# Decay exponents of a chunked scan: triangle as stationary operand, masked exponents as moving operand in two parts

### What does this kernel compute?

```python
def segsum(a):
    n = a.shape[-1]
    a_rep = jnp.broadcast_to(a[..., :, None], a.shape + (n,))
    a_rep = jnp.where(jnp.tril(jnp.ones((n, n), bool), -1), a_rep, 0.0)
    seg = jnp.cumsum(a_rep, axis=-2)
    return jnp.where(jnp.tril(jnp.ones((n, n), bool), 0), seg, -jnp.inf)
...
    a_cum = jnp.cumsum(a_dt, axis=-1)
    decay_mat = jnp.exp(segsum(a_dt))
    cb = jnp.einsum('bclgn,bcsgn->bgcls', cm, bm)
    y_diag = jnp.einsum('bgecls,bcsgep->bclgep', cb[:, :, None] * decay_mat, xdt)
```

### What was edited?

A triangle is now the stationary operand for all steps, in fp32r. The moving operand is the step's exponents times the other triangle, for four heads side by side (512 columns), in two parts: VectorE makes the high part from the rounded exponents, ScalarE the low part, one 128-column activation a head. Two matmuls a step add both parts into the bank, in place of four f32 matmuls. The exponents are split once, in the set-up.

```diff
@@ -123,6 +123,8 @@
         gates = sb("gates", [P, NT, 48], c=ph1)
         dt_all = sb("dt_all", [P, NT, SH], c=ph1)
         adt = sb("adt", [P, NT, SH], c=ph1)
+        adtr = sb("adtr", [P, 2, NT, SH], F32R, ph1)
+        gtr = sb("strict_gt_r", [P, P], F32R, ph1)
         dec = sb("dec", [P, 3, NT, SH], c=ph1)
         drow = sb("drow", [P, 3, SH], c=ph1)
         kcT = sb("kcT", [P, G, 32], c=ph1)
@@ -178,17 +180,18 @@
         piece_b = sb("piece_b", [P, 2 * WID], c=ph1)
         piece_c = sb("piece_c", [P, R * T], c=ph1)
         piece_d = sb("piece_d", [P, 3 * T], c=ph1)
-        piece_e = sb("piece_e", [P, 9 * T], c=ph1)
+        piece_e = sb("piece_e", [P, 7 * T], c=ph1)
+        piece_f = sb("piece_f", [P, 4 * T], F32R, ph1)

         def cols_e(k, n=1):
             return piece_e[:, T * k:T * (k + n)]

         tokn = cols_e(0, 6).rearrange("p (e i n) -> p e i n", e=6, i=NT)
-        full = [cols_e(6 + i) for i in range(2)]
-        amask = [cols_e(i).rearrange("p (h n) -> p h n", h=4) for i in range(2)]
-        Ldec = [cols_e(2 + i).rearrange("p (h n) -> p h n", h=4) for i in range(2)]
-        state = cols_e(4, 3).rearrange("p (c t) -> p c t", c=3)
-        stc = cols_e(7, 2).rearrange("p (c t) -> p c t", c=2)
+        full = [cols_e(6), junk[:, :]]
+        amask = [piece_f[:, 2 * T * i:2 * T * (i + 1)].rearrange("p (a h n) -> p a h n", a=2, h=4) for i in range(2)]
+        Ldec = [cols_e(i).rearrange("p (h n) -> p h n", h=4) for i in range(2)]
+        state = cols_e(2, 3).rearrange("p (c t) -> p c t", c=3)
+        stc = cols_e(5, 2).rearrange("p (c t) -> p c t", c=2)
         pT = piece_d[:, 0:WID]
         yoff = piece_d[:, :].rearrange("p (c t) -> p c t", c=3)
         sneg = [piece_a[:, WID * i:WID * (i + 1)] for i in range(2)]
@@ -249,8 +252,8 @@
         y_ready = sem("y_ready")
         o_stored, z_stored = [sem("o_stored0"), sem("o_stored1")], sem("z_stored")
         conv_done, xc_ready = sem("conv_done"), sem("xc_ready")
-        am_ready, seg_fill, seg_exp, m_ready, ymm = (sem(n) for n in (
-            "am_ready", "seg_fill", "seg_exp", "m_ready", "ymm"))
+        am_lo, am_ready, seg_fill, seg_exp, m_ready, ymm = (sem(n) for n in (
+            "am_lo", "am_ready", "seg_fill", "seg_exp", "m_ready", "ymm"))
         xdt_ready, state_ready, yz_ready, ysq_done, yn_rstd, yn_ready = (sem(n) for n in (
             "xdt_ready", "state_ready", "yz_ready", "ysq_done", "yn_rstd", "yn_ready"))
         bar = [sem("phase1_over"), sem("phase2_over"), sem("pre_over")]
@@ -697,9 +700,11 @@
                     pe.wait_ge(am_ready, g * 8 + (k + 1))
                     if k >= 2:
                         pe.wait_ge(seg_exp, g * 8 + (k - 1))
-                    for h in range(4):
-                        ins = nc.tensor.matmul((s1, s2)[k % 2][:, P * h:P * (h + 1)], amask[k % 2][:, h, :],
-                                               tri_le[:, :], start=True, stop=True)
+                    pe.wait_ge(am_lo, g * 8 + (k + 1))
+                    for a in range(2):
+                        ins = nc.tensor.matmul((s1, s2)[k % 2][:, :], gtr[:, :],
+                                               amask[k % 2][:, a, :, :].rearrange("p h n -> p (h n)"),
+                                               start=a == 0, stop=a == 1)
                     ins.then_inc(seg_fill, 1)

                 for q in range(2):
@@ -1020,7 +1025,19 @@
                         act.wait_ge(conv_done, g * 6 + 6)
                         nc.scalar.activation(xc[:, :, :], xc[:, :, :], ACT.Silu).then_inc(xc_ready, 1)

+                def am_low(k):
+
+                    if k >= 2:
+                        act.wait_ge(seg_fill, g * 8 + (k - 1))
+                    for h in range(4):
+                        e = g * SE + 4 * (k % 2) + h
+                        ins_ = nc.scalar.activation(amask[k % 2][:, 1, h, :], tri_le[:, :], ACT.Copy,
+                                                    scale=adtr[:, 1, k // 2, e:e + 1].bitcast(F32))
+                    ins_.then_inc(am_lo, 1)
+
                 o_out(1)
+                am_low(0)
+                am_low(1)
                 for c in range(NT):
                     tau, par = T_(K_XZ + 2 * c)
                     t_wait(tau)
@@ -1042,7 +1059,9 @@
                                          ACT.Exp).then_inc(seg_exp, 1)

                 seg_e(0)
+                am_low(2)
                 seg_e(1)
+                am_low(3)
                 for c in range(3):
                     tau, par = T_(K_ST + c)
                     t_wait(tau)
@@ -1052,6 +1071,8 @@
                 for k in range(8):
                     if k < 6:
                         seg_e(k + 2)
+                    if k < 4:
+                        am_low(k + 4)
                     if k % 2 == 1 and k < 7:
                         tau, par = T_(K_YO + k // 2)
                         t_wait(tau)
@@ -1263,6 +1284,13 @@
             lo(7)
             lo(8)

+            dve.wait_ge(adt_ready, 1)
+            seq.done(V.tensor_copy(adtr[:, 0, :, :], adt[:, :, :]))
+            dve.wait_ge(const_ready, CONSTS)
+            seq.done(V.tensor_copy(gtr[:, :], gt[:, :]))
+            seq.fence()
+            seq.done(V.tensor_tensor(adtr[:, 1, :, :], adt[:, :, :], adtr[:, 0, :, :].bitcast(F32), ALU.subtract))
+
             dve.wait_ge(t_rel, 13)
             seq.done(V.tensor_tensor(sq_c[:, :, :], kv_c[:, 0, :, :], kv_c[:, 0, :, :], ALU.mult))
             seq.done(V.tensor_copy(vc_all[:, :, :], kv_c[:, 1, :, :]))
@@ -1443,8 +1471,9 @@
                     c, half = k // 2, k % 2
                     if k >= 2:
                         dve.wait_ge(seg_fill, g * 8 + (k - 1))
-                    V.tensor_tensor(amask[k % 2][:, :, :], gt[:, :].unsqueeze(1).broadcast_to((P, 4, P)),
-                                    bc(adt[:, c, ds(g * SE + 4 * half, 4)], 4, P), ALU.mult).then_inc(am_ready, 1)
+                    V.tensor_tensor(amask[k % 2][:, 0, :, :], tri_le[:, :].unsqueeze(1).broadcast_to((P, 4, P)),
+                                    bc(adtr[:, 0, c, ds(g * SE + 4 * half, 4)].bitcast(F32), 4, P),
+                                    ALU.mult).then_inc(am_ready, 1)

                 am(0)
                 am(1)
```

### What does the profiler show before the change?

One profiled execution on the slowest core, in us unless ns is written; L12 is line 12 of the kernel. 1 busy time (PEld: TensorE's weight loads), 2 busy tenths in 40 slices (PEclk: granted clock), 3 DMA queues, 4 the chain that ended last, 5 costly groups with the idle time before them and its releaser, 6 DMA issues.

```text
span 1409.6 us, 16678 instructions
## 1 busy us (share of the span) xinstructions
PE 1341.8 (95%) x6333; PEld 1055.9 (75%) x6333; DVE 792.1 (56%) x1505; ACT 622.6 (44%) x1105; POOL 4.1 (0%) x19
## 2 busy tenths in 40 slices
PE   3998999999998999989999999999979999999999
PEld 2787777777676777777767888887768888888887
DVE  3427855777467774768656343333356666665222
ACT  5524565455654546454655443222353333333120
POOL 1000000000000000000000000000000000000000
PEclk9998999999999999999999999999989999999999
DMA  7311212212112122121211833333313333333231
GB/s 244 78 47 30 61 53 53 76 30 68 46 37 80 41 58 63 31 75 45 68 53 60 270 103 89 92 96 132 116 45 90 90 101 94 90 92 118 97 120 68
DMA packets 185588, 116.28 MB, mean 82 GB/s; under 512 B 25917, under 2 KB 169637, under 8 KB 185509
## 3 DMA queue, kind: packets, MB, share of 16 engines
q1 hardware_dynamic: 182053, 108.92, 26.8%
q10 hardware_dynamic: 3456, 6.29, 1.2%
HBM read 106.80 MB, written 8.39 MB: 82 GB/s over the span
## 4 chain that ended last, share of the span: by engine, by line
PE 82%; DVE 10%; ACT 5%; issue 2%; SPq 1%; DMA 0%; ACTq 0%; DVEq 0%
PE g L478 18%; PE g L479 17%; PE g L480 17%; PE ob L674 5%; PE t L471 5%; PE s L630 3%; PE s L784 1%; PE s L783 1%; PE s L782 1%; PE s L609 1%; PE t L537 1%; DVE piece_e L1485 1%; PE g L784 1%; PE t L784 1%; PE g L783 1%
## 5 line engine op out<-in xcount | busy, mean ns | idle before, releaser
L1198 DVE TENSOR_TENSOR wlo<-wraw,whi 128x1024 fp32r<-128x1024 f32 x175 | 213.7, 1222 | 207.8 <-ACT whi L816 207.6
L478 PE MATMUL g<-hT_hi,whi 128*128 128x512 f32 x616 | 264.9, 430 | 4.8 <-DVE hT_lo L1205 4.2
L479 PE MATMUL g<-hT_lo,whi 128*128 128x512 f32 x616 | 246.3, 400 | 0.0
L480 PE MATMUL g<-hT_hi,wlo 128*128 128x512 f32 x616 | 246.0, 399 | 0.0
L816 ACT ACTIVATE whi<-wraw 128x1024 fp32r<-128x1024 f32 x175 | 184.4, 1054 | 120.0 <-PE g L784 46.6
L478 PE MATMUL g<-h2T_hi,whi 128*128 128x512 f32 x352 | 141.2, 401 | 3.6 <-DVE h2T_lo L1205 3.6
L478 PEld LDWEIGHTS g<-hT_hi,whi 128*128 128x128 f32 x616 | 118.2, 192 | 29.9 <-issue 5.9
L479 PE MATMUL g<-h2T_lo,whi 128*128 128x512 f32 x352 | 140.2, 398 | 0.0
L480 PE MATMUL g<-h2T_hi,wlo 128*128 128x512 f32 x352 | 140.0, 398 | 0.0
L480 PEld LDWEIGHTS g<-hT_hi,wlo 128*128 128x128 f32 x616 | 117.4, 191 | 28.4
L479 PEld LDWEIGHTS g<-hT_lo,whi 128*128 128x128 f32 x616 | 118.3, 192 | 21.4 <-issue 1.9
(11 more groups left out here) (287 smaller groups left out, 2114.1 us busy)
## 6 DMA issues: line engine op xcount, KB each, us to landing
wraw<-in_w_in SPq DMA_DIRECT2D x152, 256.0 KB, 3.3
wraw<-in_ffn_w_up SPq DMA_DIRECT2D x88, 256.0 KB, 3.3
wraw<-in_ffn_w_down SPq DMA_DIRECT2D x44, 256.0 KB, 3.2
wraw<-in_w_proj_b SPq DMA_DIRECT2D x32, 256.0 KB, 3.3
yT_lo<-spill SPq DMA_DIRECT2D x6, 1024.0 KB, 8.1
spill<-zchan ACTq DMA_DIRECT2D x16, 256.0 KB, 2.0
wraw<-in_w_proj_a SPq DMA_DIRECT2D x16, 256.0 KB, 3.3
wraw<-in_w_out SPq DMA_DIRECT2D x16, 256.0 KB, 3.5
```

The source lines that it names most:

```text
L478: nc.tensor.matmul(gb[par][:, :], w, hi, start=k == 0, stop=False)
L479: nc.tensor.matmul(gb[par][:, :], w, lo, start=False, stop=False)
L480: return nc.tensor.matmul(gb[par][:, :], wl, hi, start=False, stop=last)
L1198: V.tensor_tensor(wlo[u % SLOTS][:, :, :], wraw[u % 2][:, :, :], whi[u % SLOTS][:, :, :].bitcast(F32), ALU.subtract).then_inc(w_lo, 1)
```

### How long did it take before?

| | |
|---|---|
| time, median of 3 runs | 1409.69 us (1409.45 to 1410.24) |
| the profiled execution's own time | 1411.29 us |
| its span | 1409.6 us |
| TensorE matmul busy | 1341.8 us, 95% |
| TensorE weight load busy | 1055.9 us, 75% |
| VectorE busy | 792.1 us, 56% |
| ScalarE busy | 622.6 us, 44% |
| granted TensorE clock, mean | 0.985 |
| chain that ended last | PE 82%, DVE 10%, ACT 5%, issue 2%, SPq 1% |

### What happened to the run time?

The kernel now needs 1.2% more time.

The changed kernel takes 1426.11 us (median of 4 runs, 1424.87 to 1427.96), against 1409.62 us before. The ratio is 1.0117, with a 95% interval of 1.01 to 1.0135: it is slower by 16.5 us. The profiled execution took 1427.96 us, and its span is 1426.2 us.

What follows compares the result with a forecast made beforehand. ScalarE holds TensorE before the GEMM, then VectorE fills the loop: plus 1.85 minus 0.5 us a group, 5.4 in four, plus about 0.5 for set-up, gives 1415.6 us; predicted 1415.5, range 1411 to 1421.

Steps and rivals of the forecast that it cites:

- the 15 us: TensorE time saved by shorter exponent matmuls, 0.5 us a set, 32 times; only the loop-entry set lies on the path.
- some 5 us more: Most that a fall of TensorE's clock, after its wait before the GEMM grows to about 3 us, would add.
- The delay by ScalarE: Ahead of the state copies, sets 2 and 3 move the third state matmul and GEMM by 1.8 to 1.9 us a group.
- The low parts of steps 0 and 1 fall where ScalarE idles: Activations of sets 0 and 1, 0.9 to 1.0 us a set, fall into idle time of ScalarE.
- The gain at the loop's entry from the shorter first exponents: At the loop's entry one set of exponent matmuls lies on the path: minus 0.5 us a group.
- The low parts of steps 4 to 7 cost nothing beside VectorE's full stretch: In the loop, where VectorE is busy 12.79 of 13 us, these ScalarE activations cost nothing.
- The 0.5 us of the three VectorE operations in the set-up: Three small VectorE operations added in the set-up cost about 0.5 us in all.
- The way to the other side: Activations overlap to 0.4 us a set and shorter exponent matmuls shorten loop steps, some 2 us a group: 1405 us.

### Why was the prediction wrong: freed TensorE time was priced at nothing, and cost its clock?

The forecast was 1415.5 us, 1411 to 1421, slower. The direction was right, and 1426.11 us lies outside of the range.

The slowdown has two main parts, nearly equal, by the starts in the profiled executions. Eight small ScalarE activations a group, placed ahead of the state copies, delay the third state matmul and the GEMM behind it: 9.2 us in four groups. Four falls of TensorE's clock cost 9.7 us, 8.4 in three groups ahead of the loop and 1.3 in one behind it. The shorter exponent matmuls at the loop's entry give back 1.4 us, and the rest of the kernel is 0.8 us shorter. The forecast had 7.4 us for the delay, nothing in its sum for the falls, and 2.0 us for the gain.

- *The main cause of the miss.* The prediction took the 15 us that the shorter exponent matmuls were to save on TensorE as harmless where they aren't on the path, and put a fall of the clock after the longer wait in the tail, at "some 5 us more". The falls cost 9.7 us. VectorE sets the loop over the eight steps: from the third product to the last it took 12.0 us a group in the kernel before, the changed kernel and every variant. So the saved matmul time became idle time: TensorE was busy 13.5 of 16.0 us there, where it had been 15.5 of 16.3 (2.0 us less for six sets of exponents, a third of a us each where half a us was forecast). Ahead of the loop the wait for the third state matmul grew from 0.3 to 3.3 us: 0.7 us by the shorter exponent matmuls, as the 1.0 us with the low parts behind the copies shows, and 2.3 us by the activations. With this added idle time the granted clock fell from 2.4 to 1.2 GHz once a group: in three groups during that wait, with the GEMM ahead of the loop starting at the low clock (its mean was 0.70 in the first), and in the third group in the GEMM behind the loop. From the third state matmul to the loop's third product those three groups took 11.5 to 11.75 us, where 9.22 had been enough before and 8.9 in the changed kernel's group without that fall. What shows it: with the exponent matmuls of the changed kernel simply made twice, it took 1414.57 us in place of 1426.11. Both stages were free of falls and together 8.1 us shorter, though the doubled matmuls at the loop's entry cost 1.6 us of their own; another 4.2 us lie in the stretches between the groups' scans, spoken of below. With the low parts moved out of the way besides, doubling the matmuls of steps 2 to 7 took the kernel from 1414.86 to 1407.24 us.
- *The delay by ScalarE: right in its mechanism, a fifth too small.* The low parts of steps 2 and 3, made on ScalarE ahead of the state copies, were said to push back the third state matmul, and the GEMM with it, by 1.8 to 1.9 us a group. It was 2.3, 9.2 us in four. Eight such activations put into the kernel before, with its own matmuls, gave the same 9.2 us in that stage and 1416.76 us in all. The four activations of one step took 1.17 us, 0.29 each, not the 0.22 to 0.25 read from copies out of PSUM with constant scale; one of these, from SBUF with a scale of its own for each partition, lasts 0.39 us. The Trainium skill, "ScalarE: Activation LUTs", section "What ACT_TABLE_LOAD costs", gives 186 ns plus 0.833 ns an element, 93 ns more for a per-partition operand, and an overlap of 93 ns; by that page the estimate is 0.386 us an activation and 1.17 us a set. The trace agrees: 0.39 us the row, 1.17 us the set.
- *The low parts of steps 0 and 1 fall where ScalarE idles: right, with nothing to spare.* The eight activations took 2.45 us where ScalarE had waited 2.64 us, and the next copy started 0.75 us behind the start of its transposes in place of 0.63.
- *The gain at the loop's entry from the shorter first exponents: 0.5 us a group forecast, 0.35 measured* (from the third state matmul to the product of step 2, 9.22 before and 8.87 us with the low parts behind the copies).
- *The low parts of steps 4 to 7 cost nothing beside VectorE's full stretch: right.* With low parts made only once in the kernel, the stages from the scan's start to the loop's end agree to 0.05 us with the run that makes them all, behind the state copies.
- *The 0.5 us of the three VectorE operations in the set-up* can't be seen: the time up to the first group's scan varies by 3.4 us between the executions.
- *The way to the other side* was that the four activations of a step take 0.4 us and that the loop's steps get shorter; they took 1.17 us, and the loop's length did not move, as VectorE sets it.

Moving the low parts behind the copies alone removed the 9.2 us, but not the falls: they came behind the loop in all four groups, where the scan's last matmuls and the first ten of the GEMM ran at half the clock, 10.7 us in that stage. The late GEMM is on the path: ScalarE has to copy its result before it may scale the output, for which the output's transposes wait.

The delay and the shorter TensorE work act together on the clock. Ahead of the loop the clock fell in one of eight groups with a wait of 2.5 to 2.6 us (none of four with the exponent matmuls doubled, one of four in the old form), in two of four with 2.1 us and the short form, and in three of four with 3.3 us. The wait alone doesn't decide it. These are counts from one execution each, and no run doubles the matmuls of steps 0 and 1 alone, so which sets keep the clock up ahead of the loop is not shown. Nor does the load of the loop decide alone: TensorE was busy the same 13.4 of 16.0 us in three groups of the changed kernel, and in one with only step 3's low part behind the copies, and no fall came behind those loops.
What stays open is the rest of the kernel. From the scaled output to the next group's scan, three stretches took 373.1 us in the profiled execution before and 368.0 to 373.1 in the others. The traces show what differs: in each of the 24 stretches of the eight kernels the clock fell 34 to 37 us behind the scaling, and stayed low for a shorter or a longer time. The stretches with a mean granted clock of 0.99 took 122.7 to 123.0 us, those with 0.97 took 124.3 to 124.5, and one with a second fall just behind the scaling, 0.96, took 125.9. The three of the kernel before:

```profile
264.90:390.79 125.89, 121.28 (x584) 91.25 (x585) 81.42 (x205) 67.84 (x150) 0.00 (x0) 0.96 0.23 63
432.87:557.41 124.54, 119.82 (x584) 89.75 (x585) 81.49 (x205) 67.70 (x150) 0.00 (x0) 0.97 0.24 64
599.49:722.19 122.70, 118.09 (x584) 88.40 (x585) 81.38 (x205) 67.86 (x150) 0.00 (x0) 0.99 0.23 65
```

What decides how long the clock stays low there no run tells. The 2.4 us by which the kernel with the low parts behind the copies and the matmuls doubled beats the one before lie in these stretches and in the start, not where it was edited.

### What carries over to other kernels?

Time saved on TensorE inside a loop that another engine paces is worth nothing there, and may be worth less: look at how busy TensorE will be left, and price a fall of its clock in what runs next (here 2.7 us behind the loop, 2.6 to 2.9 ahead of it) as the likeliest case, not as a tail. Before adding work to an engine that runs in order, find what it releases next; here the same eight activations a group, put a few lines later, cost that stage 9.2 us less. Price small instructions from rows of the same size, source and kind of scale.

### What did the runs show of the hardware?

- With the low parts behind the copies, the clock fell in all four groups at the end of a loop in which TensorE was busy 13.37 of 15.94 us, 84%, and no wait for a product was longer than 1.2 us. With the matmuls doubled, 15.70 of 16.38 us or 96%, it fell in none, and the kernel became 7.6 us faster by matmuls that change no value. Neither load decides by itself: at 84% no fall came behind the loop in three groups of the changed kernel, where one had come ahead of it, nor in one group of another kernel that had none ahead; and in the kernel before plus eight activations, at 95%, it fell once.
- The clock fell also during waits: in three of four groups of the changed kernel the low clock began before the matmul for which TensorE had waited 3.3 us.
- After a fall the fp32r matmuls of 512 columns stood 0.43 us apart against 0.23, and about ten of them passed before the clock was back, where it was low for longest.
- Four activations of 128 columns took 1.17 us, where activations of 512 columns followed each other after 0.49 us (231.94 to 232.43): more than twice the time for the same elements.
